# A hybrid mLSTM, attention and mixture-of-experts layer: output gates by tokens, an earlier second block, convolutions by bank, a shorter route

### What does this kernel compute?

```python
def rmsnorm(x, g):
    xf = x.astype(jnp.float32)
    y = xf * lax.rsqrt(jnp.mean(xf * xf, axis=-1, keepdims=True) + EPS)
    return (y * g.astype(jnp.float32)).astype(x.dtype)

def causal_conv(x, w):
    S = x.shape[1]
    xp = jnp.pad(x, ((0, 0), (CONV_W - 1, 0), (0, 0)))
    return sum(w[j] * xp[:, j:j + S] for j in range(CONV_W))

def hybrid_mixer(h, ...):
    z = h @ w_in
    qm, km, vm, om, ifm, qd, kd, vd, gates = jnp.split(z, IN_SPLITS, axis=-1)
    qk = jax.nn.silu(causal_conv(jnp.concatenate([qm, km], axis=-1), conv_w))
    qm, km = qk[..., :M_QK], qk[..., M_QK:]
    hm = mlstm_chunkwise(...)
    hm = jax.nn.sigmoid(om) * rmsnorm(hm, m_gain).reshape(B, S, M_V)
    branch_m = hm @ w_bm
    ...
    hd = diff_attention(...)
    branch_d = hd.reshape(B, S, D_V) @ w_bd
    g = jax.nn.sigmoid(gates + b_gate)
    return (g[..., :D_MODEL] * branch_m + g[..., D_MODEL:] * branch_d) @ w_out

def moe(h, ...):
    logits = (t @ w_r + b_r).astype(jnp.float32)
    top_v, top_i = lax.top_k(logits, TOP_K)
    top_w = jax.nn.softmax(top_v, axis=-1)
    combine = ...            # (tokens, experts), zero where an expert is not taken
    def expert(acc, p):
        gu = t @ wgu + bgu
        gate = jnp.minimum(gu[:, :D_FF], SWIGLU_LIMIT)
        up = jnp.clip(gu[:, D_FF:], -SWIGLU_LIMIT, SWIGLU_LIMIT)
        y = ((up + 1.0) * (gate * jax.nn.sigmoid(SWIGLU_ALPHA * gate))) @ wdn + bdn
        return acc + c[:, None] * y, None
    ...

def reference(x, ...):
    x = x + hybrid_mixer(rmsnorm(x, ...), ...)
    x = x + cross_attention(rmsnorm(x, ...), rmsnorm(mem, ...), ...)
    x = x + moe(rmsnorm(x, ...), ...)
    return rmsnorm(x, norm_final)
```

### What does the change do?

- The output gates `om` are computed with tokens on the partitions. The gate is multiplied in where VectorE normalises the mLSTM output (`mlnorm`), and the transpose of that output (`hmT`) is evacuated as the other transposes are.
- The small inputs are loaded after the second and third blocks, no longer ahead of them. Both halves of blocks 1 and 2 are split before the convolutions of `qm`.
- A convolution step now handles one bank (two chunks of 128 features); the two of `km` stand around the splits of block 3.
- The norm of x takes the square sum of its second half on VectorE, and one root for both halves.
- In the route, ranks count from one, so that one operation on them goes. The two bias matmuls that open an expert wait no longer for its gathered tokens.
- Matmuls that only fill TensorE's time: three for six ahead of the transposes of x, four for five in the route.

The rest of the diff renames a counter and adds or drops semaphores.

```diff
-    normx normx vectors xT halve wif split split qm gates split split split split km split split
-    vm lambda gate_chain split split vm om gates2 mls split split om mls mlo split split qd mls mlo
+    normx vectors xT halve wif split split split split qm conv conv gates km hi conv split lo conv
+    vm split split lambda gate_chain split split vm om gates2 mls split split om mls mlo split split qd mls mlo
...
-            small_inputs()
             for n, (step, k) in enumerate(BLOCKS):
                 if n == 0:
                     continue
+                if n == 3:
+                    small_inputs()
...
-            pool.affine_select(out=strict[:, :], in_=ones[:, 0:P], compare_op=ALU.is_gt, fill=0.0, base=0,
+            pool.affine_select(out=up_to[:, :], in_=ones[:, 0:P], compare_op=ALU.is_ge, fill=0.0, base=0,
...
-            pool.iota(slot_no[:, :], pattern=[[0, 2], [1, CAP]], base=0, channel_multiplier=0,
+            pool.iota(slot_no[:, :], pattern=[[0, 2], [1, CAP]], base=1, channel_multiplier=0,
...
-            pool.memset(rank[:, :, E:E + 1], -1.0).then_inc(consts_done, 1)
+            pool.memset(rank[:, :, E:E + 1], 0.0).then_inc(consts_done, 1)
...
-            def conv_sigmoid(step):
-                for c in range(4):
-                    i = c + (4 if step == "km" else 0)
+            halves_made = count()
+
+            def conv_sigmoid(k):
+                for i in (2 * k, 2 * k + 1):
                     act.wait_ge(conv_out, i + 1)
                     act.activation(work[:, i % 4, T:2 * T], work[:, i % 4, 0:T], ACT.Sigmoid).then_inc(conv_sig, 1)
...
-                    if step in ("om", "qd", "kd", "kx", "qx"):
-                        m = {"om": OM, "qd": QD, "kd": KD, "kx": KX, "qx": QX}[step]
+                    if step in ("qd", "kd", "kx", "qx"):
+                        m = {"qd": QD, "kd": KD, "kx": KX, "qx": QX}[step]
                         dst = m[:, (4 * k + 2 * i) * T:(4 * k + 2 * i + 2) * T]
-                    elif step in ("vm", "vd", "vx"):
-                        m = {"vm": VM, "vd": VD, "vx": VX}[step]
+                    elif step in ("vm", "om", "vd", "vx"):
+                        m = {"vm": VM, "om": OM, "vd": VD, "vx": VX}[step]
                         dst = nat(m)[:, i, k * BLK:(k + 1) * BLK]
...
-                    if step == "hmT":
-                        wait_job(act, "om", 1)
                     for j in range(2):
                         c = 2 * i + j
                         src, dst = bank[n % 4][:, j * T:(j + 1) * T], fm(HALVED[step][0])[:, c, :]
-                        if step == "hmT":
-                            act.wait_ge(hm_gated, c + 1)
-                            last = act.activation(dst, fm(OM)[:, c, :], ACT.Copy)
-                        else:
-                            v = VCOL["diff_gain"] if step == "hdT" else VCOL[GAIN[step]] + c
-                            last = act.activation(dst, src, ACT.Copy, scale=vec[:, v:v + 1])
+                        v = VCOL["diff_gain"] if step == "hdT" else VCOL[GAIN[step]] + c
+                        last = act.activation(dst, src, ACT.Copy, scale=vec[:, v:v + 1])
...
                 elif step == "normx":
-                    act.wait_ge(x_in[k], 16)
-                    root_mean_square(step, k, RES, [k])
+                    act.wait_ge(x_in[0], 16)
+                    act.activation(squares[:, 0, :], nat(RES)[:, 0, :], ACT.Square,
+                                   accum_out=stat[:, 0:1]).then_inc(norm_sq, 1)
+                    root(step, k, slice(8, 10))
...
-                elif step == "split":
-                    split(k // 2 + 1, k % 2)
+                elif step in ("split", "hi"):
+                    half = next(halves_made)
+                    split(half // 2 + 1, half % 2)
...
+                elif step == "conv":
+                    conv_sigmoid(k)
                 elif step in ("qm", "km"):
-                    conv_sigmoid(step)
+                    pass
...
-                    if step == "hmT":
-
-                        for c, src in chunks:
-                            v = VCOL["mlstm_gain"] + c
-                            dve.scalar_tensor_tensor(fm(OM)[:, c, :], src, vec[:, v:v + 1], fm(OM)[:, c, :], ALU.mult,
-                                                     ALU.mult).then_inc(hm_gated, 1)
                     dve.wait_ge(hi_part, first + i + 1)
                     for c, src in chunks:
                         upper, lower = fm(hi)[:, c, :].bitcast(f32), fm(lo)[:, c, :]
-                        if step == "hmT":
-                            last = dve.tensor_tensor(lower, fm(OM)[:, c, :], upper, ALU.subtract)
-                        else:
-                            v = VCOL["diff_gain"] if step == "hdT" else VCOL[GAIN[step]] + c
-                            last = dve.scalar_tensor_tensor(lower, src, vec[:, v:v + 1], upper, ALU.mult, ALU.subtract)
+                        v = VCOL["diff_gain"] if step == "hdT" else VCOL[GAIN[step]] + c
+                        last = dve.scalar_tensor_tensor(lower, src, vec[:, v:v + 1], upper, ALU.mult, ALU.subtract)
...
-            def convolve(step):
-
-                first = 4 if step == "km" else 0
-
-                def finish(c):
-                    chunk = first + c
+            halves_made = count()
+
+            def convolve(k):
+
+                def finish(chunk):
                     dve.wait_ge(conv_sig, chunk + 1)
                     ins = dve.scalar_tensor_tensor(fm(QK)[:, chunk, :], work[:, chunk % 4, 0:T],
-                                                   M_DK ** -0.5 if step == "qm" else 1.0,
+                                                   M_DK ** -0.5 if chunk < 4 else 1.0,
                                                    work[:, chunk % 4, T:2 * T], ALU.mult, ALU.mult)
-                    if c % 2:
+                    if chunk % 2:
...
-                for c in range(4):
-                    chunk = first + c
-                    n = TILE[step, 0] + c // 2
-                    dve.wait_ge(tile_ready, n + 1)
-                    src = bank[n % 4][:, (c % 2) * T:(c % 2 + 1) * T]
+                n = TILE["qm" if k < 2 else "km", 0] + k % 2
+                dve.wait_ge(tile_ready, n + 1)
+                for chunk in (2 * k, 2 * k + 1):
+                    src = bank[n % 4][:, (chunk % 2) * T:(chunk % 2 + 1) * T]
...
-                    if c:
-                        finish(c - 1)
-                finish(3)
+                    if chunk % 2:
+                        finish(chunk - 1)
+                finish(2 * k + 1)
...
-                link(dve.scalar_tensor_tensor(rank[:, :, 0:E], places, 1.0, picked, ALU.add, ALU.mult))
-                link(dve.tensor_scalar(rank[:, :, 0:E], rank[:, :, 0:E], -1.0, None, ALU.add))
+                link(dve.tensor_tensor(rank[:, :, 0:E], places, picked, ALU.mult))
...
                 elif step == "normx":
-                    normalise(step, k, RES, XN, [k])
+                    dve.wait_ge(x_in[1], 16)
+                    rows = nat(RES)[:, 1, :]
+                    link(dve.tensor_tensor_reduce(out=squares[:, 1, :], in0=rows, in1=rows, scale=1.0, scalar=0.0,
+                                                  op0=ALU.mult, op1=ALU.add, accum_out=stat[:, 1:2]))
+                    dve.wait_ge(norm_sq, NORM_SQ[step, k] + 1)
+                    inverse_root(step, k, slice(0, 2), slice(8, 10), D)
+                    for t in range(TT):
+                        dve.tensor_scalar(nat(XN)[:, t, :], nat(RES)[:, t, :], stat[:, 8 + t:9 + t], None,
+                                          ALU.mult).then_inc(x_normed if t == 0 else norm_done, 1)
...
-                elif step == "split":
-                    if k < 2 * (NB - 3):
-                        split(k // 2 + 1, k % 2)
+                elif step in ("split", "lo"):
+                    half = next(halves_made)
+                    split(half // 2 + 1, half % 2)
...
-                elif step in ("qm", "km"):
-                    if step == "qm":
+                elif step == "conv":
+                    if k == 0:
...
+                    convolve(k)
+                elif step in ("qm", "km"):
+                    pass
...
+                    wait_job(dve, "om", 1)
                     for j in range(2 * M_HEADS):
-                        v = HM[:, j * M_DV:(j + 1) * M_DV]
-                        last = dve.tensor_scalar(v, v, stat[:, 32 + j:33 + j], None, ALU.mult)
+                        v, gates = (m[:, j * M_DV:(j + 1) * M_DV] for m in (HM, OM))
+                        last = dve.scalar_tensor_tensor(v, v, stat[:, 32 + j:33 + j], gates, ALU.mult, ALU.mult)
...
-            keep_warm(6)
+            keep_warm(3)
...
                     for t in range(TT):
-                        pe.wait_ge(norm_done, NORM_SQ["normx", t] + 1)
+                        pe.wait_ge(x_normed if t == 0 else norm_done, 1)
...
-                    keep_warm(5)
+                    keep_warm(4)
```

(42 more changed lines are left out.)

### What did one profiled run look like?

The page is one execution under the profiler, slowest core; times in us unless marked ns, Lnnn a source line. Parts: engine busy times, 40 slices in busy tenths (PEclk is TensorE's granted clock), DMA queues, the critical chain, the costliest instruction groups (busy, mean ns, idle before and its releaser), DMA issues.

```text
span 1356.9 us, 16705 instructions
## 1 busy us (share of the span) xinstructions
PE 1308.2 (96%) x6861; PEld 688.2 (51%) x6861; DVE 414.7 (31%) x768; ACT 351.6 (26%) x554; POOL 28.8 (2%) x69
## 2 busy tenths in 40 slices
PE   9999999999999999999999999999999999999996
PEld 8799899998886333333333333333333332333332
DVE  5754666656443121111211121111211111211112
ACT  3574675844443111111111121111111111111101
POOL 1000000000200000000000000000000000000000
PEclk9999999999999999999999999999999999999998
DMA  8434344455659999999999999999999999999994
GB/s 289 174 138 152 117 168 175 165 186 186 214 215 412 384 428 427 426 429 427 430 426 430 427 430 427 428 429 427 428 428 430 427 429 427 430 427 429 428 426 200
DMA packets 63581, 470.92 MB, mean 347 GB/s; under 512 B 6677, under 2 KB 6894, under 8 KB 38702
## 3 DMA queue, kind: packets, MB, share of 16 engines
q1 hardware_dynamic: 62012, 469.54, 83.9%
q0 software_dynamic: 320, 0.66, 0.2%
q10 hardware_dynamic: 1202, 0.08, 0.1%
HBM read 469.21 MB, written 1.05 MB: 347 GB/s over the span
## 4 chain that ended last, share of the span: by engine, by line
PE 69%; DMA 26%; ACT 2%; DVE 2%; issue 1%; SPq 0%; POOL 0%; ACTq 0%; DVEq 0%; POOLq 0%
DMA ring<-in_w_gu 26%; PE bank L1332 21%; PE bank L1649 19%; PE bank L1695 12%; PE bank L1581 3%; PE bank L1598 2%; PE bank L1496 2%; PE bank L1590 1%; PE bank L1685 1%; PE bank L1349 1%; PE bank L1390 1%; PE bank L1642 1%; PE bank L1286 1%; PE bank L1676 1%; PE bank L1515 1%
## 5 line engine op out<-in xcount | busy, mean ns | idle before, releaser
L1649 PE MATMUL bank<-ring,mat 128*64 128x512 f32 x2048 | 459.7, 597 | 23.1 <-DMA ring<-in_w_gu 22.9
L1649 PEld LDWEIGHTS bank<-ring,mat 128*64 128x64 f32 x2048 | 138.9, 137 | 323.4 <-issue 267.9
L1695 PE MATMUL bank<-ring,work_t 128*64 128x512 f32 x1024 | 229.5, 601 | 0.7 <-ACT work_t L821 0.7
L1332 PE MATMUL bank<-hi,halves 128*128 128x256 f32 x1216 | 223.2, 284 | 1.7 <-DVE lo L910 1.7
L815 ACT ACTIVATE work<-work 128x512 f32<-128x512 f32 x32 | 20.1, 629 | 715.0 <-DVE work L1213 715.0
L1332 PEld LDWEIGHTS bank<-hi,halves 128*128 128x128 f32 x1216 | 191.0, 192 | 2.5 <-DVE lo L910 2.3
L1332 PE MATMUL bank<-lo,halves 128*128 128x256 f32 x608 | 171.9, 283 | 0.0
L1213 DVE TENSOR_SCALAR work<-bank 128x512 f32<-128x512 f32 x32 | 22.1, 692 | 455.4 <-PE bank L1649 455.4
L1695 PEld LDWEIGHTS bank<-ring,work_t 128*64 128x64 f32 x1024 | 72.2, 138 | 134.8 <-issue 131.4
L886 DVE TENSOR_TENSOR halves<-raw,halves 128x2048 fp32r<-128x2048 f32 x54 | 121.8, 2289 | 55.2 <-ACT halves L615 55.2
L1332 PEld LDWEIGHTS bank<-lo,halves 128*128 128x128 f32 x608 | 116.6, 192 | 0.1
(11 more groups left out here) (262 smaller groups left out, 895.7 us busy)
## 6 DMA issues: line engine op xcount, KB each, us to landing
ring<-in_w_gu SPq DMA_DIRECT2D x127, 2048.0 KB, 39.3
ring<-in_w_dn SPq DMA_DIRECT2D x63, 2048.0 KB, 39.4
raw<-in_w_in SPq DMA_DIRECT2D x15, 2048.0 KB, 7.8
raw<-in_wkv_x SPq DMA_DIRECT2D x4, 2048.0 KB, 8.6
raw<-in_w_branch_m SPq DMA_DIRECT2D x2, 2048.0 KB, 8.0
raw<-in_w_branch_d SPq DMA_DIRECT2D x2, 2048.0 KB, 7.9
raw<-in_w_out SPq DMA_DIRECT2D x2, 2048.0 KB, 8.8
raw<-in_wq_x SPq DMA_DIRECT2D x2, 2048.0 KB, 8.7
```

What stands on the lines that cost most here:

```text
L1332: last = pe.matmul(out, still(a, kk), moving(b, kk), start=kk + a + b == 0, stop=kk == KC - 1 and a == 1)
L1649: last = pe.matmul(dst[half * CAP:(half + 1) * CAP, :], xg[:, 2 * j + k, :], ring[:, slots[j], c:c + HALF], start=False, stop=j + k == 4, ...
L1695: last = pe.matmul(dst[half * CAP:(half + 1) * CAP, 0:cols.stop - cols.start], work_t[:, c * P + h * CAP:c * P + (h + 1) * CAP], ring[:, s ...
```

### How long did it take before?

| | before |
|---|---|
| time, median of 3 runs | 1356.84 us |
| the profiled execution's own time | 1358.65 us |
| its span in the trace | 1356.9 us |
| PE busy | 1308.2 us (96%) |
| DVE busy | 414.7 us (31%) |
| ACT busy | 351.6 us (26%) |
| bytes moved by DMA | 470.92 MB, mean 347 GB/s |
| chain that ended last | PE 69%, DMA 26%, ACT 2%, DVE 2% |

### What did the forecast say?

Up to the route TensorE was taken to bound the kernel, afterwards the expert stream fills the DMA engines. Terms 2.25 + 1.85 + 1.2 + 1.4 + 1.1 + 0.8 = 8.6 us, less a little, gave 1349.0 us, range 1346 to 1354.

### Did it help?

The edit hardly moved the run time (-0.42%).

The changed kernel took 1353.03 us in the median of seven runs (1350.10 to 1354.71), beside 1356.89 for the kernel before, over seven runs too. The medians differ by 3.9 us, a ratio of 0.9972; the recorded ratio is 0.9958, 95% interval 0.9947 to 0.9969, which would be 5.7 us: faster by either. The profiled execution took 1354.71 us, the longest of the seven, with a span of 1353.0.

The account below looks back on a forecast made before the run.

Parts of the forecast that it names:

- TensorE's time becomes the end's: Up to the route: whatever brings TensorE to the experts sooner should move the stream and the end by as much.
- Output gates by tokens: Two om blocks, token-major, give 1.2 us; shorter hmT evacuation most of TensorE's 1.7 us attention wait, counted as 1.4.
- The start: Ahead of the transposes of x: half the six filling matmuls and one root for two give about 1.1 us.
- The wait ahead of the second vm tiles vanishes and the clock stays up: Before the second vm tile pair: 2.25 us wait vanishes; 1.85 more if the clock fall follows it, over 144 matmuls.
- The route: In the route: bias matmuls leave the chain, 0.7 us, and one short operation with them; 0.8 in the sum.
- 0.8 us off for such waits: Taken off the summed gain, there called only "a little", for terms that uncover another wait; no place named.

### Why was the prediction half right?

The forecast was 1349.0 us, 7.8 under before, in a range of 1346 to 1354; 1353.03 was measured, 3.9 under (5.7 by the recorded ratio). The direction held, the size was half in the medians. That the median lies in the range owes something to luck: three of the seven runs were above 1354.

- **TensorE's time becomes the end's: right.** TensorE reached the first expert's weights 3.93 us earlier, and the span is 3.9 us shorter.
- **Output gates by tokens, 1.2 us from the blocks and most of 1.7 from the evacuation of hmT: right, and a little more.** With this part alone the kernel took 1355.61 us against 1359.04 (ratio 0.9979, 0.9969 to 0.9988), and its trace shows 1.2 and 2.1 us. These 3.3 us are the main cause of the measured gain.
- **The start, 1.1 us: 0.86 measured.** TensorE now waits for the normalised x instead of for its own filling matmuls.
- **The wait ahead of the second vm tiles vanishes and the clock stays up, 2.25 + 1.85 us: this is the step that failed, above all in the clock.** The wait did vanish, but only about 0.3 us of the 4.1 came through in the first trace (2.37 ahead at the end of the second om block, less 0.86 and 1.2), and about 1.7 in a second trace of the same kernel. One part is a new wait. The forecast took 0.8 us off for such waits and did not ask where they would come. Ahead of the second om block VectorE had 4.8 us of slack before: the split of block 5 was ready at 75.7 us, and TensorE came at 80.49. The changed kernel brings TensorE there at 74.8 us, 5.7 earlier, and the chain of splits, table loads, lambda and gate chain on VectorE and ScalarE still ends at 75.6. So TensorE waits 0.98 us (0.67 in the second trace). The larger part is the clock. The prediction let the lower clock go with the wait that it had followed; it came again at another place. In the first trace the granted clock fell to half at 74.7 us, as the new wait began, and cost 2.95 us in the second om block; in the second it fell at about 76.2, after the wait, and cost 1.85.
- **The route, 0.8 us: it was there, and a fall of the clock took it.** The bias matmuls did leave the chain, but the first gather ran at half the clock in both traces (3.48 and 3.46 us for 1.96), and from the router's matmuls to the first expert's weights it took 14.0 us, 13.5 before. In the trace with the step lambda moved, where the fall met filling matmuls and not the gather, it took 12.7. All six traces of kernels with the new route have a fall of the clock in it, the two with the old route have none; what brings it was not tested.

So the first trace lost 2.95 and 1.5 us to the lower clock at two places where the forecast had none, and these 4.5 us are the main cause of the shortfall; the other terms make up for one another.

What the new wait takes was tested by moving lambda, 2.9 us of work on the chain ahead of it, behind the split: the split began 3.2 us earlier, TensorE waited no longer, and the kernel took 1350.22 us against 1359.04 (ratio 0.9933, 0.9919 to 0.9948; a second kernel with the same move and one filling matmul more in the route 0.9936, 0.9923 to 0.9949), where the change as made is at 0.9958 in two jobs (0.9947 to 0.9969, 0.9944 to 0.9972). The intervals just overlap; together, 12 executions with lambda moved have a median of 1349.70 us and 13 without of 1352.72, although the kernel before took 1359.04 us in the job of the former and 1356.89 and 1357.65 in those of the latter. So with lambda moved the kernel is where the forecast had it, a ratio of 0.9942, or a little below. The new order of steps with the early second block gave nothing that can be measured: with the old order in place of it the kernel came to 0.9961 (0.9949 to 0.9974), since convolving by bank alone had brought the wait ahead of the second vm tiles down to 0.20 us.

Of the 3 us that moving lambda gave, only the wait itself, 0.7 to 1.0, is shown to come from the chain. The rest goes with the clock: the mean granted clock is 0.9932 over the 13 executions and 0.9948 over the 12, and among the six of the kernel with lambda moved the time goes from 1346.63 us at 0.998 to 1352.24 at 0.992, 0.9 us for each 0.001. By that, an estimate, 0.0016 is worth 1.5 us. Part of it lies far from the chain that was shortened: against the second trace of the changed kernel, that with lambda moved is 1.0 us ahead at the end of the second om block and wins 1.3 more in the route, by where the clock fell there. Why the clock is higher with lambda moved is not settled, and chance is not ruled out. The wait alone does not decide it: the clock also fell at this place with no wait at all (lambda moved; the old order, whose five executions all have a mean clock of 0.993), and while the wait was filled with matmuls.

### What carries over to other kernels?

Before a wait of the engine that sets the end is taken away, look up when the next thing that it needs becomes ready, and compare: the slack of the other engines there (here 4.8 us) caps what the terms ahead of that point can bring. Do not count a stretch at the lower clock as won with the wait ahead of it: here the wait went, and five of the six traces without it show such a stretch again at the second om block or just ahead of it, with a wait and without one. And of a reordering, try the smallest part first: convolving by bank was enough here.

### What did the runs show of the hardware?

The granted clock fell to 0.50 without TensorE having paused. In the changed kernel with four filling matmuls put into the new wait it fell at 74.6 us; the engine had been busy without a gap, and what it did in the 2.9 us before was the row matmuls of `gates2` (4 rows by 256 columns, then four transposes of 4x4) and the first fillers. The same place kept the full clock in the trace of the kernel with lambda moved and a fifth filling matmul in the route; its program is the same up to there as that with lambda moved alone, in whose trace the clock fell. The fall cost 1.6 us there, 1.85 and 2.95 in the two traces of the changed kernel. The Trainium skill, page "TensorE: Matmul & The Clock Gate", section "What's actually happening", says that how many matmuls run at the lower clock at the start of a kernel varies from run to run of the same kernel. These traces show the like in the middle of one: the same 48 matmuls took 12.78 and 13.88 us in the changed kernel, and 10.93 and 12.49 with lambda moved. The executions of one kernel lie 1 to 5.6 us apart, the latter more than the change gave in the medians, and single times are not enough to judge it.
